# Small inputs loaded at other places, first evictions between splits, and a branch ahead of the last scatter in a two-block transformer kernel

**Trace summary.** One profiled execution on the slowest core, in us unless ns is written; L12 is line 12 of the kernel. 1 busy time (PEld: TensorE's weight loads), 2 busy tenths in 40 slices (PEclk: granted clock), 3 DMA queues, 4 the chain that ended last, 5 costly groups with the idle time before them and its releaser, 6 DMA issues.

```text
span 1684.8 us, 18584 instructions
## 1 busy us (share of the span) xinstructions
PE 1493.6 (89%) x7551; PEld 849.9 (50%) x7552; DVE 455.2 (27%) x776; ACT 416.7 (25%) x495; POOL 457.5 (27%) x360
## 2 busy tenths in 40 slices
PE   5999689999898998988888999887898998989997
PEld 4777533333233333323333333333796776789986
DVE  1525431111121211112111111213353188143311
ACT  3455210110010101001010010104453643354331
POOL 3824200000000000000000000004686462779993
PEclk8899979999999999999999999998999999999999
DMA  6721669999999999999999999996554222545540
GB/s 211 265 71 51 244 267 428 427 428 427 428 428 428 428 427 428 427 428 428 428 428 426 428 428 428 428 428 234 158 182 139 101 76 87 164 149 180 196 150 25
DMA packets 93522, 502.57 MB, mean 298 GB/s; under 512 B 10315, under 2 KB 40643, under 8 KB 68739
## 3 DMA queue, kind: packets, MB, share of 16 engines
q1 hardware_dynamic: 91984, 499.04, 73.7%
q10 hardware_dynamic: 1459, 2.36, 0.5%
HBM read 500.33 MB, written 1.05 MB: 298 GB/s over the span
## 4 chain that ended last, share of the span: by engine, by line
PE 53%; DMA 33%; DVE 6%; ACT 3%; issue 2%; SPq 1%; POOL 1%; ACTq 0%; DVEq 0%
DMA ring<-in_w_up_gate 30%; PE PS L787 14%; PE PS L500 9%; PE PS L501 9%; PE PS L502 9%; PE PS L805 5%; DMA ring<-in_w_ple_gate 1%; DMA arena<-in_p 1%; SPq L420 1%; PE PS L756 1%; ACT w_high L1130 1%; DMA ring<-in_w_in 1%; PE PS L1032 1%; POOL w_low L1984 1%; PE PS L509 1%
## 5 line engine op out<-in xcount | busy, mean ns | idle before, releaser
L1984 POOL TENSOR_TENSOR w_low<-ring,w_high 128x512 fp32r<-128x512 f32 (+1 forms) x356 | 457.3, 1320 | 1201.6 <-ACT w_high L1130 1201.4
L787 PE MATMUL PS<-ring,arena 128*64 128x512 f32 x2048 | 459.0, 599 | 33.8 <-DMA ring<-in_w_up_gate 33.7
L787 PEld LDWEIGHTS PS<-ring,arena 128*64 128x64 f32 x2048 | 141.8, 138 | 335.0 <-issue 269.0
L805 PE MATMUL PS<-ring,arena 128*64 128x512 f32 x1024 | 238.7, 621 | 28.0 <-ACT arena L1248 28.0
L1241 ACT ACTIVATE arena<-arena 128x512 f32<-128x512 f32 x32 | 20.1, 630 | 774.7 <-DVE arena L1689 774.7
L1130 ACT ACTIVATE w_high<-ring 128x2048 fp32r<-128x2048 f32 (+1 forms) x89 | 166.0, 1878 | 143.3 <-PE PS L502 113.4
L805 PEld LDWEIGHTS PS<-ring,arena 128*64 128x64 f32 x1024 | 75.9, 142 | 168.6 <-issue 168.6
L500 PE MATMUL PS<-w_high,XNT_h 128*128 128x512 f32 (+1 forms) x336 | 136.9, 407 | 17.7 <-DVE XNT_l L1426 7.8
L1689 DVE TENSOR_SCALAR arena<-PS 128x512 f32<-128x512 f32 x32 | 22.1, 692 | 469.4 <-PE PS L787 469.4
L500 PE MATMUL PS<-XNT_h,w_high 128*128 128x256 f32 (+1 forms) x464 | 131.5, 283 | 3.5 <-DVE XNT_l L1426 3.5
L501 PE MATMUL PS<-w_low,XNT_h 128*128 128x512 f32 (+1 forms) x336 | 132.7, 395 | 0.0
(11 more groups left out here) (329 smaller groups left out, 1436.1 us busy)
## 6 DMA issues: line engine op xcount, KB each, us to landing
ring<-in_w_up_gate SPq DMA_DIRECT2D x128, 2048.0 KB, 24.3
ring<-in_w_down SPq DMA_DIRECT2D x64, 2048.0 KB, 22.2
ring<-in_w_in SPq DMA_DIRECT2D x35, 1024.0 KB, 5.3
ring<-in_w_gate_up SPq DMA_DIRECT2D x22, 1024.0 KB, 5.1
ring<-in_w_down SPq DMA_DIRECT2D x11, 1024.0 KB, 4.9
ring<-in_w_out SPq DMA_DIRECT2D x8, 1024.0 KB, 5.1
ring<-in_w_ple_gate SPq DMA_DIRECT2D x4, 1024.0 KB, 22.1
ring<-in_w_ssd_proj SPq DMA_DIRECT2D x4, 1024.0 KB, 5.0
```

The source lines that it names most:

```text
L787: ins = nc.tensor.matmul(PS[64 * (n % 2):64 * (n % 2) + 64, 4 + n // 2, :], x, w[:, n * 512:(n + 1) * 512], start=False, stop=c == KC - 1, ...
L805: ins = nc.tensor.matmul(PS[64 * n:64 * n + 64, 7, :], lhs, w[:, k, n * 512:(n + 1) * 512], start=(j, k) == (0, 0), stop=(j, k) == (1, 3))
L1984: ins = nc.gpsimd.tensor_tensor(LOW[raw_slot(key)][:, at], slot(raw_slot(key))[:, at], HIGH[m % BUF][:, at].bitcast(F32), ALU.subtract)
```

**Starting point.**

| what | value |
|---|---|
| time, median of 3 | 1685.92 us |
| the profiled execution: its own time / its span | 1686.74 / 1684.8 us |
| TensorE (PE) busy | 1493.6 us, 89% |
| VectorE, ScalarE, GpSimd busy | 455.2, 416.7, 457.5 us |
| granted TensorE clock, mean | 0.967 |
| DMA rate while the experts run | 426 to 428 GB/s |
| HBM read | 500.33 MB |

**Task.**

```python
def first_block(x, p, positions, ...):
        xn = _rmsnorm(x, g_mix_norm[i])
        proj = xn @ w_in[i]                                    # 1024 x 3584
        q_a = _rmsnorm(_heads(sb_q, SB_HEADS), sb_q_gain[i])   # head norms; also k_a
        y_a = _stick_breaking(q_a, k_a, _heads(sb_v, SB_HEADS))
        q_b = _rope(_rmsnorm(_heads(r_q, RET_HEADS), ret_q_gain[i]), positions)
        y_b = _retention(q_b, k_b, _heads(r_v, RET_HEADS))
        y_b = _group_norm(y_b, ret_gn_gain[i], ret_gn_bias[i]) * jax.nn.silu(r_g)
        x = x + jnp.concatenate([y_a, y_b], axis=-1) @ w_out[i]
        hn = _rmsnorm(x, g_ffn_norm[i]).reshape(b * s, d)
        x = x + _moe(hn, w_router[i], b_router[i], w_up_gate[i], b_up_gate[i], w_down[i], b_down[i])
        gate = jax.nn.sigmoid(_rmsnorm(x, g_ple_norm[i]) @ w_ple_gate[i])
        x = x + (p[i] @ w_ple_proj[i]) * gate

# in _moe, for each expert e:
        hgu = xb @ w_up_gate[e] + b_up_gate[e]                 # 1024 x 2048
        x_glu = jnp.minimum(hgu[:, :D_EXPERT], SWIGLU_LIMIT)
        x_lin = jnp.clip(hgu[:, D_EXPERT:], -SWIGLU_LIMIT, SWIGLU_LIMIT)
        hact = x_glu * jax.nn.sigmoid(SWIGLU_ALPHA * x_glu) * (x_lin + 1.0)
        return hact @ w_down[e] + b_down[e]                    # 1024 x 1024

def second_block(x, w_in, q_norm, k_norm, ...):                # head norms with q_norm, k_norm
        ...
```

**Change tried.** The small rows move. The head-norm gains are no longer spread over 128 partitions by SyncE's queue, but loaded as single rows by ScalarE's; the other gains are queued behind the first ring of weights. The bias rows of the experts, b_down and p are loaded behind retention, b_down into an area of its own that is copied to its place later. In the first norm the evictions stand between the splits, and VectorE subtracts half of the first two pieces. The four banks that collect the experts' sums are cleared by a product of zeros with the rounded bias rows instead of float32 constants. The second norm's squares stand around its evictions. Behind the experts the sums are transposed unscaled, the norm's scale goes into the sigmoid, and the branch stands in front of the last scatter.

```diff
@@ sync engine
             sp.dma_start(pos_i[:, :], a["positions"].to_broadcast([P, T])).then_inc(sem("gains"), 16)
-            for at, name in GAINS:
-                n = a[name].shape[1]
-                sp.dma_start(bc[:, at:at + n], a[name].to_broadcast([P, n])).then_inc(sem("gains"), 16)
-            for at, name, parts in SWAPPED:
-                dst = bc[:, at:at + HD].rearrange("p (i b j) -> p i b j", i=parts, b=2)
-                src = a[name].to_broadcast([P, HD]).rearrange("p (i b j) -> p i b j", i=parts, b=2)
-                for b in range(2):
-                    sp.dma_start(dst[:, :, b, :], src[:, :, 1 - b, :]).then_inc(sem("gains"), 16)
             for key in keys[3:RAW]:
                 load(key)
             sp.dma_start(cst[:, C_EARLY:], a["consts"][:, C_EARLY:NCST]).then_inc(sem("consts_late"), 16)
+            for at, name in GAINS:
+                n = a[name].shape[1]
+                sp.dma_start(bc[:, at:at + n], a[name].to_broadcast([P, n])).then_inc(sem("consts_late"), 16)
@@ tensor engine
             def arrived(key):
                 pe.wait_ge(sem("w_low"), number[key] + 1)
+                if number[key] < FIRST_LOW:
+                    pe.wait_ge(sem("first_low"), number[key] + 1)
...
+                elif i == 2:
+                    transposes(X, NORM_BANK[i], "xnT_ps", "x2", 0)
...
-                    ins = nc.tensor.matmul(PS[64 * odd:64 * odd + 64, 4, j:j + 1], bc[:, at:at + HD], cc(C_ID, 1), start=True, stop=True)
+                    ins = nc.tensor.matmul(PS[64 * odd:64 * odd + 64, 4, j:j + 1], bc[0:1, at:at + HD], cc(C_ID, 1, 1), start=True, stop=True)
...
+            pe.wait_ge(sem("bias_low"), 2)
             for b in range(3):
-                nc.tensor.matmul(PS[:, b, :], SEL.bitcast(F32), cc(C_DM, 512), start=True, stop=False, skip_group_check=True)
+                nc.tensor.matmul(PS[:, b, :], SEL, BUP[:, 0:512], start=True, stop=False, skip_group_check=True)
...
+                    if u == GROUP:
+                        pe.wait_ge(sem("flags"), 1)
+                        any_more = pe.value_load(flag_i[0:1, 96:97])
...
-            pe.wait_ge(sem("y_slots"), E + 1)
-            scatter("scattered")
-            pe.wait_ge(sem("flags"), 1)
-            any_more = pe.value_load(flag_i[0:1, 96:97])
+            def last_scatter():
+                pe.wait_ge(sem("y_slots"), E + 1)
+                for tb in range(NTB):
+                    for n in range(2):
+                        ins = nc.tensor.matmul(PS[:, 2 * tb + n, :], SPT[64 * n:64 * n + 64, tb * P:(tb + 1) * P],
+                                               YS[64 * n:64 * n + 64, :], start=False, stop=False, skip_group_check=True)
+                    ins.then_inc(sem("scattered"), 1)
             with pe.If(any_more > 0):
+                last_scatter()
...
             with pe.Else():
-                pe.wait_ge(sem("scattered"), E + 1)
+                last_scatter()
@@ scalar engine
             for at, rows, src in vec_rows:
                 act.dma_start(VECS[at:at + rows, :], src).then_inc(sem("vecs"), 16)
+            for at, name in HEAD_ROWS:
+                act.dma_start(bc[0:1, at:at + HD], a[name]).then_inc(sem("gains"), 16)
+            for at, name in SWAPPED:
+                dst, src = (x.rearrange("o (i b j) -> o i b j", i=2, b=2) for x in (bc[0:1, at:at + HD], a[name]))
+                for b in range(2):
+                    act.dma_start(dst[:, :, b, :], src[:, :, 1 - b, :]).then_inc(sem("gains"), 16)
...
             norm(0, None)
-            split_to(2)
+            split_to(0)
             act.wait_ge(sem("vecT"), 1)
-            norm_evac(0, V_MIX)
+            norm_evac(0, V_MIX, (0, 1))
+            split_to(1)
+            norm_evac(0, V_MIX, (2, 3))
             split_to(3)
...
             group_out(6)
+            act.wait_ge(sem("ret_y"), 1)
+            up_rows = a["b_up_gate"][0].rearrange("e (k h n) -> h e k n", k=2, h=2)
+            # four loads of up_rows into BUR, two of b_down into BDS, one of p into PIN
...
...
+            act.wait_ge(sem("late_in"), LATE_IN)
+            nc.scalar.activation(BUP, BUR, ACT.Copy).then_inc(sem("bias_high"), 1)
-            norm(1, "x1")
+            load_table(ACT.Sqrt)
+            square(0, "x1")
             norm_evac(1, V_FFN)
+            square(1, "x1")
...
-            norm(2, "x2")
-            norm_evac(2, V_PLE)
+            load_table(ACT.Sqrt)
+            norm_evac(2, V_PLE)
+            norm(2, "x2")
...
-            nc.scalar.activation(SG, banks(0, 4), ACT.Sigmoid).then_inc(sem("ple_gate"), 1)
+            for tb in range(NTB):
+                act.wait_ge(sem("xn"), 2 * 2 + tb + 1)
+                nc.scalar.activation(SG[:, tb * D:(tb + 1) * D], banks(2 * tb, 2), ACT.Sigmoid,
+                                     scale=stat[:, 6 + tb:7 + tb]).then_inc(sem("ple_gate"), 1)
@@ vector engine
-            norm_evac(0, V_MIX)
+            def first_low(m):
+                dve.wait_ge(sem("w_high"), m + 1)
+                at = slice(SLOT // 2, SLOT)
+                low(LOW[raw_slot(keys[m])][:, at], slot(raw_slot(keys[m]))[:, at], HIGH[m % BUF][:, at]).then_inc(sem("first_low"), 1)
+            first_low(0)
+            norm_evac(0, V_MIX, (0, 1))
+            first_low(1)
+            norm_evac(0, V_MIX, (2, 3))
...
-            V.memset(YS, 0.0).then_inc(sem("y_slots"), 1)
+            V.tensor_copy(YS, BDS).then_inc(sem("y_slots"), 1)
...
-            dve.wait_ge(sem("scattered"), E + 1 + (PASSES - 1) * E)
             for tb in range(NTB):
+                dve.wait_ge(sem("scattered"), E + tb + 1)
                 x = X[:, tb * D:(tb + 1) * D]
                 tt(x, x, banks(2 * tb, 2), ALU.add).then_inc(sem("x2"), 1)
             dve.wait_ge(sem("x2"), 2)
-            norm(2)
             norm_evac(2, V_PLE)
+            # the two reciprocals of the norm, which the sigmoid takes
@@ gpsimd
-                for part in range(4):
+                for part in range(2 if m < FIRST_LOW else 4):
```

More of the change, by code:

```diff
@@ L72 @@
 NVEC = V_CB + CC
-B_SBQ, B_SBK, B_RQ, B_RK, B_Q2, B_K2 = (i * HD for i in range(6))
-B_GG = 6 * HD
+B_SBQ, B_SBK, B_RQ, B_RK, B_Q2, B_K2 = 0, HD, 2 * HD, 4 * HD, 6 * HD, 8 * HD
+B_GG = 10 * HD
 B_GB = B_GG + 512
@@ L81 @@
 B_DSK = B_ALOG + 2 * SSDH
[L82 to L86, removed]
+NBC = B_DSK + SSDH
 TWO_PI_INV = float(1.0 / (2 * np.pi))
@@ L206, in build_program @@
                  "rms xn xnT_ps xnT_high xnT w_high w_low yt_high ybT_high pT_high attT_high attn_out first_rows sb_z_read proj_sb head_sq head_sd "
-                 "qkT_ps qkT sb_z sb_a sb_l sb_m sb_tail sb_t sb_e sb_pv yt trig_r trig "
+                 "qkT_ps qkT sb_z first_low sb_l sb_m sb_tail sb_t sb_e sb_pv yt trig_r trig "
                  "qk_scaled ret_s ret_w ret_y yb ybT_ps ybT x1 "
@@ L280, in build_program @@
         BUP = parts_at("BUP", arena_byte + 4 * 13312, 1024)
+        BDS = area(15360, 512)
         GLU, SIG, LIN, HH = (area(15360 + 512 * j, 512) for j in range(4))
@@ L385, in build_program @@
         LATE_IN = 7 * 16
-        GAINS = [(B_SBQ, "sb_q_gain"), (B_SBK, "sb_k_gain"), (B_RQ, "ret_q_gain"), (B_RK, "ret_k_gain"),
-                 (B_Q2, "q_norm_2"), (B_K2, "k_norm_2"), (B_GG, "ret_gn_gain"), (B_GB, "ret_gn_bias"),
-                 (B_RT, "b_router"), (B_DTB, "dt_bias_f_2"), (B_DTB + SSDH, "dt_bias_b_2"),
+        FIRST_LOW = 2
+        GAINS = [(B_GG, "ret_gn_gain"), (B_GB, "ret_gn_bias"), (B_RT, "b_router"), (B_DTB, "dt_bias_f_2"), (B_DTB + SSDH, "dt_bias_b_2"),
                  (B_ALOG, "a_log_f_2"), (B_ALOG + SSDH, "a_log_b_2"), (B_DSK, "d_skip_2")]
-        SWAPPED = [(B_Q2S, "q_norm_2", 2), (B_K2S, "k_norm_2", 2), (B_RQS, "ret_q_gain", 1), (B_RKS, "ret_k_gain", 1)]
-        GAINS_IN = (1 + len(GAINS) + 2 * len(SWAPPED)) * 16
+        HEAD_ROWS = [(B_RQ, "ret_q_gain"), (B_RQ + HD, "ret_q_gain"), (B_RK, "ret_k_gain"), (B_RK + HD, "ret_k_gain"),
+                     (B_SBQ, "sb_q_gain"), (B_SBK, "sb_k_gain"), (B_Q2, "q_norm_2"), (B_K2, "k_norm_2")]
+        SWAPPED = [(B_Q2 + HD, "q_norm_2"), (B_K2 + HD, "k_norm_2")]
+        GAINS_IN = (1 + len(HEAD_ROWS) + 2 * len(SWAPPED)) * 16
+        LATE_CONSTS = (1 + len(GAINS)) * 16
         block = ctx.enter_context(nc.Block())
@@ L653, in _ @@
             pe.wait_ge(sem("gains"), GAINS_IN)
-            for j, at in enumerate((B_RQ, B_RQS, B_RK, B_RKS, B_SBQ, B_SBK, B_Q2, B_Q2S, B_K2, B_K2S)):
+            for j, at in enumerate((B_RQ, B_RQ + HD // 2, B_RK, B_RK + HD // 2, B_SBQ, B_SBK, B_Q2, B_Q2 + HD, B_K2, B_K2 + HD)):
                 for odd in range(2):
-                    ins = nc.tensor.matmul(PS[64 * odd:64 * odd + 64, 4, j:j + 1], bc[:, at:at + HD], cc(C_ID, 1), start=True, stop=True)
+                    ins = nc.tensor.matmul(PS[64 * odd:64 * odd + 64, 4, j:j + 1], bc[0:1, at:at + HD], cc(C_ID, 1, 1), start=True, stop=True)
             ins.then_inc(sem("vecT_ps"), 1)
@@ L674, in _ @@
             seg(2, 1)
```

(64 more changed lines are left out.)

**Forecast.** Three limits were named: weight pieces at the start, late small inputs at the expert entry, then the weight stream at 427 to 428 GB/s. 8 + 13 + 6, about 27 us off 1685.92, gave 1659 us, range 1651 to 1668.

**Outcome.** Run time went down by 1.7%.

The kernel after takes 1655.68 us (median of 6 runs, 1653.79 to 1658.33) against 1685.97 us before (median of 6, 1680.8 to 1687.11). The ratio is 0.9831, 95% interval 0.9815 to 0.9847: about 30 us faster, inside the range given.

What follows compares the result with a forecast made beforehand.

Steps and rivals of the forecast that it cites:

- The start: Program start: fourth weight piece, queued behind 22 small gain loads, no longer makes TensorE wait 7.6 us; counted as 8 in all.
- the clock: At the program's start, TensorE no longer cooled by the gap: 1 to 2 us more on top of 7 us.
- twelve more issues on ScalarE: Ahead of ScalarE's first square: small issues cost some 5 us, roughly won back by reordered splits and evictions.
- The entry: Expert 0's entry: inputs loaded behind retention arrive in time, so the whole weight stream moves up 12 to 13 us.
- the router: At the router: a microsecond more may come.
- The rate of the stream: From the first release to the experts' end, DMA engines run at 427 to 428 GB/s.
- The exit: Behind the experts: raw transposes and evictions first, with the branch out of the way, save about 6 us.
- share for the branch: Behind the experts: moving the branch out of the way contributes to the about 6 us, without a separate size.
- The other side: Early ScalarE issues delay the first product 10 us or more, expert 0 awaits its weights: about 1690 us; slower 0.02.

**Why the prediction was right, and where its steps missed.**

The main cause of the gain is that small loads were taken off the paths of the weights, at two places; a shorter norm behind the experts adds to it. Putting the experts' small inputs back behind the second norm cost 18.7 us (1674.4 against 1655.7), putting the head-norm gains back at the head of SyncE's queue 10.6 us, and putting the norm back 5.2 us. The old order of the first evictions cost 1.7 us (1657.4), and float32 zeros in place of the new ones nothing (1654.9). The first three add up to 34.5, more than the 30.3 gained. Putting the inputs back moved the first release by 19.0 us, where the entry had won 14.8: 1.5 us of the difference arose between the last residual add and the release, 2.8 ahead of that add, where TensorE's clock was lower in that profile.

By places, the forecast of 8, 13 and 6 us stands against 11.6 at the start, 14.8 at the entry and 3.6 behind the experts in the two profiles, with 2.1 in the expert stage that had not been counted. So the total came out near the forecast partly because misses of both signs offset each other.

**The start, forecast at 8 us: right in kind, too small.** It was said that the fourth piece of weights stands behind 22 small loads, and that TensorE loses 7.6 us by it and 1 to 2 by the clock. SyncE issued that piece at 25.85 us before and at 5.57 after. The stage gained 11.7 us, and with the queue put back TensorE stood idle for 12.85 us at the same place. The mis-sized term is the clock. Windows of the kernel before (last three columns: granted clock, DMA share, GB/s):

```profile
19.00:23.00 4.00, 4.00 (x10) 3.13 (x11) 2.20 (x6) 1.06 (x3) 4.00 (x5) 0.50 0.40 145
...
45.00:51.00 6.00, 5.43 (x14) 4.29 (x15) 3.89 (x5) 5.19 (x5) 6.00 (x6) 0.53 1.04 418
```

The same of the kernel after:

```profile
19.00:23.00 4.00, 3.64 (x16) 2.95 (x17) 3.38 (x7) 4.00 (x6) 2.89 (x3) 1.00 1.05 386
...
45.00:51.00 6.00, 6.00 (x32) 4.95 (x30) 5.03 (x4) 0.00 (x0) 6.00 (x5) 1.00 0.33 125
```

Before, TensorE ran at the lower of its two levels (1.2 of 2.4 GHz) for 4 us behind an idle time of 5.5 us, and for most of 6 us behind the one of 7.6. Half of 4.0 busy us and 0.47 of 5.4 are some 2 + 2.5 us, where 1 to 2 had been counted; after, it ran at full clock in both windows. The first 2 us lay ahead of the wait of 7.6 us and only lengthened the work in front of it: they count because that wait is gone. The Trainium skill's page "TensorE: Matmul & The Clock Gate", section "HAM oscillation — how this bites in real kernels", describes the pattern of a wait for DMA after which TensorE starts throttled; this trace agrees, with 0.53 behind the wait for the piece that came late (its transfer landed at 38.3 us, its split and subtraction ended at 45.5). The forecast that twelve more issues on ScalarE would cost about 5 us and be roughly won back held: the first product came at 19.36 us instead of 19.00. Without the issues, but with the new order of splits and evictions, it came at 15.14, so the issues cost 4.2 us; with them and the old order it came at 21.29.

**The entry, forecast at 12 to 13 us: right in its mechanism, without the clock.** The forecast was that p lands late beside expert 0's weights, that TensorE waits for ScalarE's copy behind it, and that the whole stream of weights starts earlier when the inputs are there in time. The first release moved by 26.4 us, 11.6 of them from the start, so the entry gave 14.8, and the end of the experts moved with it: release to end took 928.4 us before and 926.3 after. Expert 0's first product came 24.3 us earlier, so 12.7 of the 14.8 were won ahead of it, as forecast, most of them the wait of 10.5 us for the copy. Of these 12.7, 0.9 us came at the router, where a microsecond had been held possible (4.51 us from the residual add to the next product before, 3.65 after). The other 2.1 are a term that was put at nothing: behind its wait of 10.5 us TensorE started expert 0 at the lower clock (0.61 from 220 to 226 us), and the first release followed the first product by 5.8 us; after, at full clock, by 3.8. The rate of the stream, read as 427 to 428 GB/s, is 426 to 428 in the profile before; nothing hangs on that.

That p was the late one held for the kernel before: p landed 18.1 us after its issue, b_down, issued 0.9 and 0.5 us ahead of it, after 4.7 and 7.2. But it depends on the order of the issues. With the inputs put back behind the second norm, b_down was issued behind expert 0's last weights and was nearly as late as p (16.9 and 18.2 us against 19.1); with p then moved away alone, ScalarE waited for b_down nearly as long (its copy started 1.4 us earlier), and the release came only 2.5 us earlier. Landing times in the kernel before (KB each, median us from issue to landing):

```profile
arena<-in_b_up_gate ACTq DMA_DIRECT2D x4, 128.0 KB, 6.0
arena<-in_p ACTq DMA_DIRECT2D x1, 256.0 KB, 18.1
arena<-in_b_down ACTq DMA_DIRECT2D x2, 64.0 KB, 5.9
```

In the kernel after with the loads put back behind the second norm:

```profile
arena<-in_b_up_gate ACTq DMA_DIRECT2D x4, 128.0 KB, 10.3
arena<-in_p ACTq DMA_DIRECT2D x1, 256.0 KB, 19.1
arena<-in_b_down ACTq DMA_DIRECT2D x2, 64.0 KB, 17.5
```

And with the loads behind retention, in the kernel after:

```profile
arena<-in_b_up_gate ACTq DMA_DIRECT2D x4, 128.0 KB, 2.8
arena<-in_p ACTq DMA_DIRECT2D x1, 256.0 KB, 2.8
arena<-in_b_down ACTq DMA_DIRECT2D x2, 64.0 KB, 2.3
```

64 KB take 17.5, 5.9 or 2.3 us, by what is in flight ahead of them. The Trainium skill's page "DMA: Bandwidth & Descriptors", section "Issuing engines are not separate DMA queues", says that transfers started by different engines run on the same 16 DMA engines and interleave. The trace agrees in that ScalarE's loads were held up by weights that SyncE had issued: in the kernel before p landed at 214.4 us, and the two loads of weights issued within 0.5 us of it at 210.5 and 215.6.

**The exit, forecast at 6 us: right at its place, with a wrong share for the branch.** From the last down product to the first PLE product it took 16.8 us before and 10.9 after. The forecast gave a share to the branch in front of the scatter. With the norm alone put back and the branch left where it is, the distance was 16.8 again. ScalarE's four splits of the next weights end 7.4 us behind the last down product in both kernels and come ahead of the norm's work, so an earlier scatter meets an engine that isn't free. In the profiled run after, some 2.3 us of the gain are given back further on, at two waits of TensorE that both kernels have: 1.1 behind the one that ends at 1265 us (granted clock 0.61 over 8 us, 0.76 before) and 1.2 behind the one that ends at 1317 us (0.52 over 6 us, 0.72 before). Other kernels with the new norm show these losses or not, and why was not settled.

**The other side.** It was feared that ScalarE's early issues would delay the first product by 10 us and that expert 0 would wait for its own weights. The first product came 0.4 us later, and TensorE shows no wait for weights at expert 0.

**What to carry to other kernels.**

In front of a long stretch that is bound by a stream of transfers, look for the event that starts the stream, and for what holds that event up: here a microsecond won there was kept to the end, within some 2 us. Load small inputs in a stretch where the DMA engines are idle, and neither ahead of nor beside the first large transfers; beside them, less than a microsecond in the order of issues decided which small load came late. Count the clock with a long wait: in the kernel before TensorE ran at a granted clock of 0.50, 0.53 and 0.61 behind waits of 5.5, 7.6 and 10.5 us, which cost another 2 to 2.5 us each.

**What the runs showed of the hardware that was not expected.**

The stream of the experts' weights takes nearly the same time in all eight kernels, 926.0 to 928.4 us from first release to last product, whatever came before it. Two small loads issued 0.5 us apart landed 7.2 us (64 KB) and 18.1 us (256 KB) after their issue, beside weights from another engine's queue; it was not the size alone, since 64 KB issued behind the same weights took 16.9 to 18.6 us in other kernels. And kernels that are the same in a stage differ there by 2 to 3 us with TensorE's clock: the last residual add in front of the router came at 175.19 us in the profile after and at 178.13 with only the zeros changed, which act later (granted clock from 165 to 175 us: 0.98 and 0.76). Differences between single profiles below that are not to be read as effects of a change.
